# Decay and in-context-rate low-rank products issued in couples on the two row halves of TensorE

### Which function is being tuned?

```python
shifted = token_shift(proj[..., :N_SHIFT], prev @ w_in[:, :N_SHIFT], mu)
r, k, v, w_lo, a_lo = split_cols(shifted, SHIFT_SIZES)        # w_lo, a_lo: 64 columns each
w_log = -softplus(-(w0 + tanh(w_lo) @ w2)) - 0.5              # "W" in the kernel
decay = exp(-exp(w_log))
a = sigmoid(a0 + a_lo @ a2)                                   # "A" in the kernel
kk = k * k_k; kk = kk / max(sqrt(sum(kk * kk)), 1e-12)        # the sum: "N" in the kernel
k = k * (1.0 + (a - 1.0) * k_a)
# per token: S = S (diag(decay) - kk^T (a * kk)) + v^T k ; o = S r
```

### Which lines change?

The three W and three A products of a pair get a new order. Before they came W0 W1 W2 A0 A1 A2 (the digit is the token block and the PSUM bank), each followed by one of the eight R products. Now they come as W0 A1, W2 A0, A2 W1, with two R products ahead of each couple and two after the last. The two products of a couple read different row halves and write different banks. The numbers of the jobs on the banks, the slot from which VectorE and ScalarE take the decay (`W_END`) and the rate (`A_END`), and the wait of the next low-rank weight load follow the new order. `slots()` is unchanged, so each product's slot comes from the cost of what stands before it.

```diff
@@ job_list
     for i in range(NP):
-        jobs += [((job, i), FULL) for job in ("K", "W", "A", "N", "V")]
+        jobs += [(("K", i), FULL), (("W", i), (0, 2)), (("A", i), FULL), (("W", i), (1,)), (("N", i), FULL), (("V", i), FULL)]
         jobs += [(("VT", i), (0, 1))]
...
-LOW_RANK = [(job, b, 0, 1) for job in "WA" for b in FULL]
+LOW_RANK = [(job, b, 0, 1) for job, b in (("W", 0), ("A", 1), ("W", 2), ("A", 0), ("A", 2), ("W", 1))]
 OWN_R = [("R", 6, kt, KT) for kt in range(KT)]
 PRODUCTS = [("K", b, kt, KT) for b in FULL for kt in range(KT)] + \
-           OWN_R[0:2] + [x for pair in zip(LOW_RANK, OWN_R[2:]) for x in pair] + [("N", b, 0, 1) for b in FULL] + \
+           [x for n in range(3) for x in OWN_R[2 * n:2 * n + 2] + LOW_RANK[2 * n:2 * n + 2]] + OWN_R[6:8] + \
+           [("N", b, 0, 1) for b in FULL] + \
            [("V", b, kt, KT) for b in FULL for kt in range(KT)]
...
+W_END, A_END = max(ENDS["W", b] for b in FULL), max(ENDS["A", b] for b in FULL)
@@ sync engine, weight loads of a pair
                 if i:
-                    sp.wait_ge(done[2], JOB[2, ("A", before)])
+                    sp.wait_ge(done[1], JOB[1, ("W", before)])
                     pair_part(i, "L", W_LORA, WP)
@@ scalar engine, first_phase
-                if s == ENDS["A", 2] + 1:
+                if s == A_END + 1:
                     for b in FULL:
                         act.wait_ge(out_of[b], JOB[b, ("A", i)])
                     f(A, A, ACT.Copy, bias=1.0).then_inc(rate_ready, 1)
-                if s == ENDS["W", 2] + 5:
+                if s == W_END + 5:
                     act.wait_ge(ldr, i + 1)
@@ vector engine, first_phase
-                if s == ENDS["W", 2] + 2:
+                if s == W_END + 2:
                     for b in FULL:
                         dve.wait_ge(out_of[b], JOB[b, ("W", i)])
                     step(V_.tensor_scalar(LD, LD, -HALF_DECAY, -HALF_DECAY, ALU.mult, ALU.add))
```

### What does the profiler show before the change?

One profiled execution on the slowest core, in us unless ns is written; L12 is line 12 of the kernel. 1 busy time (PEld: TensorE's weight loads), 2 busy tenths in 40 slices (PEclk: granted clock), 3 DMA queues, 4 the chain that ended last, 5 costly groups with the idle time before them and its releaser, 6 DMA issues.

```text
span 1319.8 us, 33494 instructions; the slowest of 8 cores (1292.2 to 1319.8 us)
## 1 busy us (share of the span) xinstructions
PE 1212.7 (92%) x15280; PEld 1044.9 (79%) x15280; DVE 530.9 (40%) x1123; ACT 479.1 (36%) x921; POOL 139.2 (11%) x92
## 2 busy tenths in 40 slices
PE   5789999998899999999999999999999988789995
PEld 2678788697688688688688688688688677689995
DVE  1632342514363563554554563563563554210001
ACT  5341433412452453453453453453452443120001
POOL 0000000001210310210210210210310200000000
PEclk9699899898999999899999999999999899688887
DMA  7221111201100100100100100100100080379351
GB/s 220 55 90 41 68 61 48 77 17 46 50 3 18 52 3 18 52 3 19 52 2 19 52 2 18 52 2 18 52 3 18 2 249 10 99 233 318 127 175 17
DMA packets 22701, 81.28 MB, mean 62 GB/s; under 512 B 4240, under 2 KB 6496, under 8 KB 20384
## 3 DMA queue, kind: packets, MB, share of 16 engines
q1 hardware_dynamic: 21472, 76.49, 18.6%
q0 software_dynamic: 1088, 2.64, 0.7%
HBM read 77.01 MB, written 2.11 MB: 60 GB/s over the span
## 4 chain that ended last, share of the span: by engine, by line
PE 78%; DVE 8%; ACT 7%; issue 2%; SPq 1%; POOL 1%; DMA 0%; DVEq 0%; ACTq 0%
PE bank L518 73%; ACT phase L971 6%; PE bank L737 3%; PE bank L822 1%; DVE phase L1378 1%; DVE kept L1452 1%; ACT L971 1%; DVE x_low L1267 1%; DVE phase L1270 1%; PE bank L784 1%; POOL phase L497 1%; SPq L378 1%; DMA phase<-in_w_glo 0%; DVE phase L1398 0%; DVE phase L1462 0%
## 5 line engine op out<-in xcount | busy, mean ns | idle before, releaser
L518 PE MATMUL bank<-phase 64*64 64x64 f32 (+2 forms) x5528 | 283.8, 230 | 39.8 <-DVE phase L1398 13.8
L518 PEld LDWEIGHTS bank<-phase 64*64 64x64 f32 (+2 forms) x5528 | 226.3, 138 | 109.8 <-issue 69.8
L518 PE MATMUL bank<-phase,kept 64*64 64x64 f32 (+2 forms) x2368 | 240.0, 275 | 15.8 <-ACT phase L971 11.2
L971 ACT ACTIVATE phase<-bank 64x256 f32<-64x256 f32 (+1 forms) x422 | 156.0, 370 | 222.6 <-PE bank L518 114.1
L518 PEld LDWEIGHTS bank<-phase,kept 64*64 64x64 f32 (+1 forms) x2368 | 211.4, 181 | 26.1 <-issue 8.8
L518 PE MATMUL bank<-kept 128*128 128x129 f32 (+5 forms) x816 | 168.4, 336 | 6.7 <-DVE kept L1422 4.2
L518 PE MATMUL bank<-kept,phase 64*64 64x64 f32 (+2 forms) x3608 | 148.3, 222 | 6.9 <-DVE phase L1462 3.5
L518 PEld LDWEIGHTS bank<-kept,phase 64*64 64x64 f32 (+2 forms) x3608 | 131.2, 136 | 25.1 <-issue 19.8
L518 PEld LDWEIGHTS bank<-kept 128*128 128x128 f32 (+3 forms) x816 | 110.1, 188 | 49.4 <-issue 27.4
L518 PE MATMUL bank<-x_high,wk_high 128*128 128x342 f32 x312 | 112.1, 359 | 18.6 <-DVE x_low L1267 18.6
L971 ACT ACTIVATE phase<-bank,kept 128x342 f32<-128x342 f32 (+2 forms) x120 | 63.9, 537 | 155.2 <-PE bank L518 150.5
(11 more groups left out here) (147 smaller groups left out, 1391.5 us busy)
## 6 DMA issues: line engine op xcount, KB each, us to landing
kept<-in_w_gu SPq DMA_DIRECT2D x44, 512.0 KB, 17.8
kept<-in_w_pair SPq DMA_DIRECT2D x32, 512.0 KB, 4.2
kept<-in_w_d SPq DMA_DIRECT2D x8, 1408.0 KB, 9.8
kept<-in_w_gla SPq DMA_DIRECT2D x8, 1024.0 KB, 5.0
phase<-in_xT SPq DMA_DIRECT2D x8, 513.0 KB, 11.7
kept<-in_w_gla SPq DMA_DIRECT2D x8, 512.0 KB, 5.4
kept<-in_w_o SPq DMA_DIRECT2D x8, 512.0 KB, 8.3
kept<-in_consts SPq DMA_DIRECT2D x1, 1568.0 KB, 11.5
```

Of the source, the lines that this page charges most:

```text
L518: return nc.tensor.matmul(out, lhsT, rhs, start=start, stop=stop)
L971: return nc.scalar.activation(out, in_, func, bias=bias, scale=scale)
```

### How long did it take before?

| what | value |
|---|---|
| time, median of 3 runs | 1300.72 us (1298.29 to 1301.86) |
| profiled execution, slowest core (core 3) | span 1319.8 us; the eight cores 1292.2 to 1319.8 us |
| granted TensorE clock, mean of a core's span | 0.930 (core 3) to 0.952 |
| TensorE busy | 1212.7 us, 92% of the span |
| VectorE, ScalarE, GpSimd busy | 530.9, 479.1, 139.2 us |
| chain that ended last | TensorE 78%, VectorE 8%, ScalarE 7% |

### What did the forecast say?

TensorE was taken to set the pace in the sweep; couples save 1.0 us, a 2.5 us wait replaces 1.23, net about +0.3 us in each of seven sweeps, +2 us; first pair even. Predicted 1302.5 us, range 1294 to 1311.

### Faster or slower?

Slower: a run takes 2.2% more time than it did.

The changed kernel is slower. Its median of six runs is 1334.29 us (1325.35 to 1370.66), the kernel before 1300.96 us in the same six rounds; the ratio is 1.0225 with a 95% interval of 1.017 to 1.028. On the chips used, the cores of one die often ran at a lower granted clock, also in the kernel before, so the ratio is taken over the fast runs alone, and in what follows single cores without that loss are compared. A period here runs from the first chunk step that waits for the state in one sweep to the same step in the next.

The account below looks back on a forecast made before the run.

Parts of the forecast that it names:

- The price of the sum: Decay scaling and running sum on VectorE, at slot 11 instead of 6: 0.68 and 2.29 us, ahead of step 7's state update.
- the reckoning of the queue: Scaling and sum stand ahead of VectorE's state update; TensorE has one N and a chunk step meanwhile: about 2.5 us wait.
- The forecast of a wait of 2.5 us: TensorE before chunk step 7 of each sweep: a wait of about 2.5 us, where two waits made 1.23.
- The couples: Low-rank products on different row halves may run side by side: two couples save some 0.5 us each, 1.0 a sweep.
- The prediction's net of +0.3 us: In each of seven sweeps, couples' saving against the longer wait before step 7: about +0.3 us, +2 us in all.
- The first pair: With no sweep: three couples save 1.5 us, the later decay sum takes about as much from the start of V.
- The rival that was named: Halves do not overlap: each sweep loses 1.3 us, about 1310 us; slower by over 0.3% was given 0.30.

### Why was the prediction wrong?

The forecast was no measurable change, 1302.5 us with a range to 1311; measured were 1334.29 us (median of six; the ratio to the kernel before is 1.0225, with an interval of 1.017 to 1.028). The range was missed.

**The main cause.** The new order puts the last decay product late, and with it the running sum of the decay on VectorE, at the moment when GpSimd makes the keys from the rate. There the decay scaling and the sum take 1.33 and 4.30 us in place of 0.68 and 2.29, the state update behind them is late, and TensorE stands 5.09 us before chunk step 7 of every sweep; the clock that TensorE is granted falls from 1.00 to 0.50 meanwhile and stays there for some 4.4 us behind the wait. A period, from the wait in one sweep to that in the next, takes 102.71 us in the mean of six on core 5, in place of 98.84. With GpSimd's key products held until the sum had ended, and nothing else altered, the sum took 2.29 us again, the wait 2.45 us, and the mean period fell to 100.23 us: 2.5 of the 3.9 us. It was 98.25 us in a sweep whose clock held, which few did. The time of the whole program did not fall with it: in its lowest run two cores lost time outside of the sweeps. That most of the program's loss is this meeting is shown by periods and by the spans of the other six cores (1289.8 to 1306.1 us, against 1314.2 to 1325.1 in the changed kernel).

**What holds VectorE up.** Timeline of the changed kernel, core 5, VectorE and GpSimd in two sweeps with different starts:

```profile
644.28 1.20 POOL L483 TENSOR_SCALAR phase<-phase,kept 128x1025 f32<-128x1025 f32 x1 [29.43 <-ACT phase L973]
644.69 1.33 DVE L1379 TENSOR_SCALAR phase<-phase 128x1025 f32<-128x1025 f32 x1 [1.68 <-ACT phase L973]
646.01 2.34 POOL L488 TENSOR_TENSOR phase<-phase 128x1025 f32<-128x1025 f32 x1 [0.53 <-POOL phase L483]
646.06 4.43 DVE L1380 TENSOR_TENSOR_SCAN phase<-kept,phase 128x1024 f32<-128x1024 f32 x1
...
849.53 1.20 POOL L483 TENSOR_SCALAR phase<-phase,kept 128x1025 f32<-128x1025 f32 x1 [29.43 <-ACT phase L973]
850.30 0.98 DVE L1379 TENSOR_SCALAR phase<-phase 128x1025 f32<-128x1025 f32 x1 [2.03 <-ACT phase L973]
850.90 2.57 POOL L488 TENSOR_TENSOR phase<-phase 128x1025 f32<-128x1025 f32 x1 [0.17 <-POOL phase L483]
851.31 4.30 DVE L1380 TENSOR_TENSOR_SCAN phase<-kept,phase 128x1024 f32<-128x1024 f32 x1
```

The sum ends 2.14 us after the key product in both sweeps (650.49 against 648.35, and 855.61 against 853.47), nearly its own length alone. The scaling ends 0.54 and 0.55 us after GpSimd's first product. Had VectorE run at half rate beside GpSimd, the second sum would have done 1.08 of its 2.29 us by 853.47 and ended at 854.68. It stood until GpSimd was done and then ran nearly in full; its row counts the standing as busy time. The Trainium skill, "SBUF — State Buffer", section "SBUF: two separate sides", says that VectorE and GpSimd share one pair of ports as an exclusive lock, held for the whole instruction while the other blocks, where the VectorE instruction has two inputs in SBUF or runs in a mode that uses two ports. The sum reads two SBUF tensors, and its rows agree; in which mode the scaling ran no row shows.

The trace of the kernel before held the sign. VectorE's scaling of the keys (L1382) takes 1.28 us where GpSimd is done, in two of the eight pairs of core 5. In the other six it meets GpSimd's last product (L490), takes 1.60 to 2.30 us and ends 1.08 or 1.09 us behind it. Core 5, GpSimd and VectorE:

```profile
550.69 1.28 DVE L1382 SCALAR_TENSOR_TENSOR phase<-phase,kept 128x1025 f32<-128x1025 f32 x1
...
745.89 2.39 POOL L490 TENSOR_TENSOR kept<-phase 128x1024 f32<-128x1024 f32 x1
747.76 1.60 DVE L1382 SCALAR_TENSOR_TENSOR phase<-phase,kept 128x1025 f32<-128x1025 f32 x1
```

**The price of the sum was the step that failed.** The prediction counted the scaling and the sum as 0.68 and 2.29 us at their new place, from rows where GpSimd had nothing to do beside them, and so a wait of 2.5 us. With the key products held back the wait is 2.45 us; the reckoning of the queue was right, and its price for VectorE wrong by 2.66 us (1.33 + 4.30 - 0.68 - 2.29), which made the wait 5.09 us. The prediction had seen that the keys come earlier and the decays later and asked only whether there was time for both, not whether they now fall together.

**The clock was left out.** The forecast of a wait of 2.5 us carried no price for what follows it. The kernel before already pays it in some sweeps: on its eight cores the granted clock falls to 0.50 at 18 of the 56 waits of 0.88 us. With the key products held back it falls at 53 of 56 waits of about 2.45 us, in the changed kernel at all 56 of about 5.1 us. That the longer wait is the cause is argued from these counts, and no wait was varied alone. One such fall costs 1.4 us or more in a period (99.66 against 98.25 us, both with a wait of 2.45; before, 100.80 against 98.39). Core 5 of the kernel before, behind a wait of 0.88 us, and that period (stretch: length, busy us and count of each engine, granted clock, DMA share, GB/s):

```profile
537.50:543.84 6.34, 6.34 (x26) 3.75 (x27) 2.22 (x8) 2.87 (x5) 3.30 (x2) 0.50 0.75 258
537.50:638.30 100.80, 97.69 (x1544) 80.78 (x1545) 50.09 (x110) 43.71 (x89) 16.11 (x9) 0.97 0.07 24
```

**The couples do what was claimed, and more.** Two couples in a sweep were put at 1.0 us. With the decay sum cut to 64 columns in both kernels, the period is 96.40 us with them and 97.73 without: 1.33 us. The couple of A2 and W1 takes 0.84 us, while one such product had cost about 0.77.

**The sum by periods.** These are single sweeps of several runs; only the last two had a clock that fell. From 98.39 us before: the couples take off 1.33, and the old place of the sum 0.66 (98.39 - 97.73), which gives 96.40. The late place with its wait of 2.45 us adds 1.85 (98.25). The clock, at its commonest, adds 1.4 (99.66). GpSimd beside the sum adds the other 2.84 (102.50), of which the longer wait is 2.64 (5.09 - 2.45). The prediction's net of +0.3 us is 98.25 - 98.39 = -0.14 without the last two.

**The first pair** was put at no change. Its V products do start later, after a wait of 4.8 us for VectorE, whose sum meets GpSimd's product here too (4.31 us). But a wait of 4.5 us at its chunk products falls to 1.2 on core 5: TensorE comes to it 4.2 us later, and what it waits for comes only 0.9 us later. From its first R to the first chunk step the pair took 95.0 us against 96.5 (core 5: 333.87 to 428.91, and 332.28 to 428.79).

**The rival that was named**, that the halves do not run side by side, did not come about. With the same late order and nothing coupled the mean period is 103.97 us, 1.2 us longer than with the couples.

### What carries over to other kernels?

When a reorder moves an instruction in time, look up what every other engine does at the new moment, GpSimd above all: a duration read from rows where GpSimd was idle may not hold beside a GpSimd instruction. Compare the rows of one instruction over several sweeps, as a longer one can be the sign (1.28 and 1.60 us above). Here one more wait, which held GpSimd back until VectorE's sum was done, took the mean period of core 5 from 102.7 to 100.2 us, without a change to any of the instructions. And before issue order is changed for TensorE's sake, find the last of the products that a long instruction of another engine waits for, and count what TensorE has left to do behind it.

### What was not expected of the hardware?

- VectorE did not share with GpSimd at a lower rate but stood: its running sum ended 2.14 us after GpSimd's product, whether it had started 0.05 or 0.41 us after it.
- The same wait left the granted clock at 1.00 in one sweep of a core and brought 0.50 in another: a wait of 0.88 us brought it in 18 of 56, one of about 2.45 us in 53 of 56. What decides between sweeps with the same wait was not tried.
- Not every VectorE instruction stood: the state update, which reads PSUM, took 0.28 us in the midst of a GpSimd product (at 759.14 us, the product from 757.94 to 760.30).
- Two products of 64 rows by 128 columns on the two row halves took 0.84 us together. The Trainium skill, "TensorEngine Tiling (Array Packing)", section "Key Properties", says that different tiles can load weights and multiply in parallel; the row agrees.
